# Probability tiles multiplied five units after their scores, masks loaded in pairs, constants as one array

### Which function is being tuned?

```python
def reference(x, ...):                       # x: (4, 4096, 1024)
    h = rmsnorm(x, attn_norm_g)
    hq, hf, hi, hg, aq, ak, av, gl = split(h @ w_in)
    y_hg = hgrn2_mix(hq, hf, hi, hg, lb, hg_out_norm_g) @ w_branch_hg    # chunkwise gated recurrence
    qh, kh = rmsnorm(aq, q_norm_g), rmsnorm(ak, k_norm_g)                # 8 heads of 128
    y_at = moba_attention(qh, kh, av, rel_bias_table) @ w_branch_attn
    merged = sigmoid(gl[0]) * y_hg + sigmoid(gl[1]) * y_at
    x = x + merged @ w_out
    h2 = rmsnorm(x, ffn_norm_g)
    return x + (silu(h2 @ w_ffn_gate) * (h2 @ w_ffn_up)) @ w_ffn_down

def moba_attention(q, k, v, rel_table):      # blocks of 256 keys
    kmean = mean of k over each block
    sel = top 3 fully past blocks of q . kmean
    p = softmax over own block (causal) and the selected blocks, with a bias by distance
    return p @ v
```

### What was edited?

- P tiles: six instead of four, four of them laid over the two tiles `rs3` (norm factors of the projection jobs, and scratch of `select`). `pv` runs five items behind `qk` instead of three, `mask_mul` two behind instead of one. The divide, transpose and copy of a finished query block move to fixed items, with one more item between divide and transpose. The exponential of a head's unit 0 now waits for `select` to have finished both halves.
- Masks: laid out in DRAM one row per masked unit, in order of use; two units per transfer (1 KB for each partition) into six slots of two, instead of one unit per transfer into eight. The write of the first half is two transfers instead of one, of the second four instead of one.
- The five VectorE operations of the recurrence's slot `T_ST` are spread over four slots.
- Constants: six small transfers (gains, recurrence gamma, validity mask, one row of the bias table) become one array of 128 x 284, laid out by the host and requested in their place behind x tile 3; `gB` is requested behind x tile 0 instead of ahead of it, the first bias table `Btf` behind tile 7 instead of tile 3.

```diff
+PVLAG = 5
+NCHUNK = 6
...
-    mask8 = ar.alloc([128, 8, 256], BF16)
+    mask_in = ar.alloc([128, NCHUNK, 2, 256], BF16)
...
-    rs3 = ar.two([128, 512], F32)
-    PT = [ar.alloc([128, 512], BF16) for _ in range(4)]
+    rs_pair = ar.alloc([128, 1024], F32)
+    rs3 = [rs_pair[:, 0:512], rs_pair[:, 512:1024]]
+    PT = [ar.alloc([128, 512], BF16) for _ in range(2)]
+    PT += [rs_pair.bitcast(BF16)[:, i * 512:(i + 1) * 512] for i in range(4)]
...
-        return s_ - 1 if s_ >= 1 and n == min(4, 2 * s_ + 1) else -1
+    FIRST = [s_ * (s_ + 1) for s_ in range(8)]
+    EVAC_AT = {FIRST[s_] + PVLAG: s_ - 1 for s_ in range(1, 8)}
+    TR_AT = {FIRST[s_] + PVLAG + 2: s_ - 1 for s_ in range(1, 8)}
+    COPY_AT = {FIRST[s_] + PVLAG + 3: s_ - 1 for s_ in range(1, 8)}
...
-                if x >= 3:
-                    pv(h, x - 3)
-                if tr_item(*UNITS[x]) >= 0:
-                    tr(8 * h + UNITS[x][0] - 1)
+                if x >= PVLAG:
+                    pv(h, x - PVLAG)
+                if x in TR_AT:
+                    tr(8 * h + TR_AT[x])
...
-                    for ui in (69, 70, 71):
+                    for ui in range(72 - PVLAG, 72):
...
+                if x == 0:
+                    act.wait_ge(S["g_m0"], 2 * h + 2)
...
-                if x - 1 in MASK_AT:
-                    mask_mul(h, x - 1)
-                if n == 3 and s_ >= 1:
-                    evac(8 * h + s_ - 1)
-                if x >= 1 and tr_item(*UNITS[x - 1]) >= 0:
-                    att_copy(8 * h + UNITS[x - 1][0] - 1)
+                if x - 2 in MASK_AT:
+                    mask_mul(h, x - 2)
+                if x in EVAC_AT:
+                    evac(8 * h + EVAC_AT[x])
+                if x in COPY_AT:
+                    att_copy(8 * h + COPY_AT[x])
...
+        k = grp(j, s_, T_ST + 1)
...
+        k = grp(j, s_, T_ST + 2)
...
+        k = grp(j, s_, T_ST + 3)
...
-        sp.dma_start(out=gB, in_=attn_g.partition_broadcast(128)).then_inc(S["gB_in"], 16)
...
+            if ti == 0:
+                sp.dma_start(out=gB, in_=attn_g.partition_broadcast(128)).then_inc(S["gB_in"], 16)
             if ti == 3:
-                sp.dma_start(out=gq_s, in_=qg.rearrange("o d -> d o")).then_inc(S["c_in"], 16)
-                sp.dma_start(out=gk_s, in_=kg.rearrange("o d -> d o")).then_inc(S["c_in"], 16)
-                sp.dma_start(out=hgain, in_=hgg.rearrange("o d -> d o")).then_inc(S["c_in"], 16)
-                sp.dma_start(out=lbraw, in_=lbg.rearrange("l (h p) -> p l h", p=128),
-                             allow_slow_non_contiguous=True).then_inc(S["c_in"], 16)
-                sp.dma_start(out=vm, in_=vm_in).then_inc(S["c_in"], 16)
-                sp.dma_start(out=b31, in_=relb[31:32, :].partition_broadcast(128)).then_inc(S["c_in"], 16)
+                sp.dma_start(out=cst, in_=cst_in).then_inc(S["c_in"], 16)
+            if ti == 7:
                 sp.dma_start(out=Btf, in_=btab_in[0].rearrange("p a b -> p (a b)")).then_inc(S["bt_in"], 16)
...
-                if NM * h + i >= 8:
-                    sp.wait_ge(S["a_mul"], NM * h + i - 7)
-                sp.dma_start(out=mask8[:, (NM * h + i) % 8, :],
-                             in_=mask_d[h, n:n + 1, s_ * 256:(s_ + 1) * 256].partition_broadcast(128)).then_inc(
-                                 S[f"mk_in{(NM * h + i) % 8}"], 16)
+                if c >= NCHUNK:
+                    sp.wait_ge(S["a_mul"], 2 * (c - NCHUNK + 1))
+                sp.dma_start(out=mask_in[:, c % NCHUNK, :, :].rearrange("p a t -> p (a t)"),
+                             in_=mask_d[r0:r0 + 2, :].rearrange("(o a) t -> o (a t)", o=1).partition_broadcast(128)).then_inc(
+                                 S[f"mk_in{c % NCHUNK}"], 16)
```

More of the change, by code:

```diff
@@ L103 @@
     "wq2_in wq_in wv_in fg_in0 fg_in1 fg_in2 fg_in3 fu_in0 fu_in1 fu_in2 fu_in3 mk_in0 mk_in1 mk_in2 "
[2 rows of a table removed]
+    "mk_in3 mk_in4 mk_in5 o_st0 o_st1 x1_st0 x1_st1 x1_st2 x1r_in0 x1r_in1 x_in0 x_in1 x_in2 x_in3 x_in4 "
+    "x_in5 x_in6 x_in7 xres_in0 xres_in1 xres_in2 "
 ).split()
@@ L118, in build_program @@
     w_in = din("w_in", [D, INC])
[L119 to L123, removed]
     w_bh = din("w_branch_hg", [D, D])
@@ L130, in build_program @@
     w_fd = din("w_ffn_down", [DFF, D])
-    vm_in = din("vmask", [128, 16, 16])
+    cst_in = din("cst", [128, 284])
     btab_in = din("btab", [H, 128, 2, 128])
@@ L150, in build_program @@
     identf = arena_t[:, 0:128]
-    mask_d = nc.dram_tensor("mask_d", [H, 16, NOWN], BF16).ap()
+    mask_d = nc.dram_tensor("mask_d", [H * 60, 256], BF16).ap()
     w_in_v = w_in.rearrange("(kt p) c -> p kt c", p=128)
@@ L208, in build_program @@
     w_end = ar.off
[L209 to L212, removed]
+    cst = ar.alloc([128, 284], F32)
+    gq_s, gk_s, hgain = cst[:, 0:1], cst[:, 1:2], cst[:, 2:3]
+    b31 = cst[:, 4:12]
+    lbraw = cst[:, 12:28].rearrange("p (l h) -> p l h", l=2)
+    vm = cst[:, 28:284].rearrange("p (i n) -> p i n", i=16)
     gm = rs3[0][:, 0:256].rearrange("p (i n) -> p i n", i=16)
@@ L221, in build_program @@
     att_tm = ar.two([128, 2, 128], BF16)
-    lbraw = ar.alloc([128, 2, H], F32)
     lb_s = ar.alloc([128, H], F32)
@@ L226, in build_program @@
     tmp8 = ar.alloc([128, H], F32)
-    hgain = ar.alloc([128, 1], F32)
     tri = ar.alloc([128, 128], BF16)
@@ L350, in build_program @@
     NM = len(MASKED)
-    def tr_item(s_, n):
-        return s_ - 1 if s_ >= 1 and n == min(4, 2 * s_ + 1) else -1
+    FIRST = [s_ * (s_ + 1) for s_ in range(8)]
+    EVAC_AT = {FIRST[s_] + PVLAG: s_ - 1 for s_ in range(1, 8)}
+    TR_AT = {FIRST[s_] + PVLAG + 2: s_ - 1 for s_ in range(1, 8)}
+    COPY_AT = {FIRST[s_] + PVLAG + 3: s_ - 1 for s_ in range(1, 8)}
     users = []
@@ L363, in build_program @@
             users.append(("u", 72 * h_ + x_))
-            if tr_item(*UNITS[x_]) >= 0:
-                users.append(("tr", 8 * h_ + UNITS[x_][0] - 1))
+            if x_ in TR_AT:
+                users.append(("tr", 8 * h_ + TR_AT[x_]))
             if x_ == 10:
@@ L509, in pv @@
             u, gs = 72 * h + ui, 8 * h + s_
-            P = PT[u % 4]
+            P = PT[u % 6]
             O = PS[3 + s_ % 2]
@@ L705, in act_attn @@
                 act.wait_ge(S["a_qk"], u + 1)
+                if x == 0:
+                    act.wait_ge(S["g_m0"], 2 * h + 2)
                 if n == 0 and s_ < 2:
-                    act.activation(out=PT[u % 4][:, 0:w], in_=PS[RB[("u", u)]][:, 0:w], func=AF.Exp,
+                    act.activation(out=PT[u % 6][:, 0:w], in_=PS[RB[("u", u)]][:, 0:w], func=AF.Exp,
                                    bias=vm[:, 0, 0:1]).then_inc(S["a_exp"], 1)
                 else:
-                    act.activation(out=PT[u % 4][:, 0:w], in_=PS[RB[("u", u)]][:, 0:w],
+                    act.activation(out=PT[u % 6][:, 0:w], in_=PS[RB[("u", u)]][:, 0:w],
                                    func=AF.Exp).then_inc(S["a_exp"], 1)
@@ L847, in mask_copy @@
             if half == 1:
-                dve.wait_ge(S["mk_out"], 16 * (2 * h + 1))
+                dve.wait_ge(S["mk_out"], 16 * (6 * h + 2))
             dve.tensor_copy(out=mask_out, in_=psb(bank)[0:16, 0:1024]).then_inc(S["g_mT"], 1)
@@ L852, in mask_mul @@
             i = NM * h + MASK_AT[x]
-            P = PT[(72 * h + x) % 4].rearrange("p (r t) -> p r t", r=2)
+            c = i // 2
+            P = PT[(72 * h + x) % 6].rearrange("p (r t) -> p r t", r=2)
             dve.wait_ge(S["a_exp"], 72 * h + x + 1)
-            dve.wait_ge(S[f"mk_in{i % 8}"], 16 * (i // 8 + 1))
-            dve.tensor_tensor(out=P, in0=P, in1=mask8[:, i % 8, :].unsqueeze(1).broadcast_to([128, 2, 256]),
+            if i % 2 == 0:
+                dve.wait_ge(S[f"mk_in{c % NCHUNK}"], 16 * (c // NCHUNK + 1))
+            dve.tensor_tensor(out=P, in0=P, in1=mask_in[:, c % NCHUNK, i % 2, :].unsqueeze(1).broadcast_to([128, 2, 256]),
                               op=ALU.mult).then_inc(S["a_mul"], 1)
@@ L889, in dve_attn @@
             else:
+                if x == 0 and h > 0:
+                    mask_mul(h - 1, 70)
                 if x == 1 and h > 0:
@@ L904, in dve_attn @@
             yield
+        mask_mul(7, 70)
         evac(63)
@@ L950, in dve_step @@
         if k >= 0:
-            nk2 = nk_t[:, 256:512].rearrange("p (c t) -> p c t", c=2)
             dve.wait_ge(S["h_sm"], 2 * k + 2)
@@ L956, in dve_step @@
                               op=ALU.add).then_inc(S["h_st"], 1)
+        nk2 = nk_t[:, 256:512].rearrange("p (c t) -> p c t", c=2)
+        k = grp(j, s_, T_ST + 1)
+        if k >= 0:
             dve.wait_ge(S["h_nk"], k + 1)
@@ L981, in dve_main @@
         att.upto(4 + LAG)
-        dve.wait_ge(S["c_in"], 96)
+        dve.wait_ge(S["c_in"], 16)
         dve.tensor_tensor(out=tmp8, in0=lbraw[:, 1, :], in1=lbraw[:, 0, :], op=ALU.subtract).then_inc(S["c_d"], 1)
@@ L1099, in pool_main @@
         pool.dma_start(out=Wq, in_=w_cols(C_AQ, 0)).then_inc(S["wq_in"], 16)
-        pool.wait_ge(S["c_in"], 96)
```

(30 more changed lines are left out.)

### What does the profiler show before the change?

The page is one execution under the profiler, slowest core; times in us unless marked ns, Lnnn a source line. Parts: engine busy times, 40 slices in busy tenths (PEclk is TensorE's granted clock), DMA queues, the critical chain, the costliest instruction groups (busy, mean ns, idle before and its releaser), DMA issues.

```text
span 2126.8 us, 45834 instructions; the slowest of 8 cores (2084.0 to 2126.8 us)
## 1 busy us (share of the span) xinstructions
PE 1828.5 (86%) x15283; PEld 1160.1 (55%) x15456; DVE 1101.3 (52%) x2604; ACT 1027.8 (48%) x1996; POOL 452.7 (21%) x661
## 2 busy tenths in 40 slices
PE   3668688888788698888888887799999999999999
PEld 2446466666566566656656656544444444444444
DVE  2565466756657656757757756522215443443111
ACT  4776466767666666766766666511114311111000
POOL 3232212222212212212212212322323111110000
PEclk9879899999999999999999999999999999999999
DMA  9313502402402503503403412633429377441233
GB/s 205 112 51 36 63 18 35 73 9 44 66 7 44 68 6 46 70 2 51 65 4 57 57 11 52 87 42 37 40 20 284 99 89 94 40 40 11 89 113 105
DMA packets 236499, 130.00 MB, mean 61 GB/s; under 512 B 150128, under 2 KB 218352, under 8 KB 236272
## 3 DMA queue, kind: packets, MB, share of 16 engines
q0 software_dynamic: 143984, 42.48, 19.7%
q1 hardware_dynamic: 92288, 84.60, 15.7%
HBM read 152.19 MB, written 17.30 MB: 80 GB/s over the span
## 4 chain that ended last, share of the span: by engine, by line
PE 60%; DVE 11%; issue 10%; ACT 9%; DMA 6%; SPq 2%; POOL 2%; DVEq 1%; ACTq 0%; another core or an unknown queue 0%; POOLq 0%
PE ps L1337 7%; PE ps L1356 7%; PE ps L1332 7%; DMA arena<-mask_d 5%; PE ps L437 4%; PE ps L464 4%; PE ps L588 3%; PE ps L1155 3%; PE ps L1168 3%; PE ps L1163 3%; PE ps L1159 3%; PE ps L526 2%; PE ps L1240 2%; ACT arena L710 2%; PE ps L443 2%
## 5 line engine op out<-in xcount | busy, mean ns | idle before, releaser
L710 ACT ACTIVATE arena<-ps 128x512 bf16<-128x512 f32 (+1 forms) x560 | 315.1, 592 | 189.6 <-PE ps L500 149.8
L856 DVE TENSOR_TENSOR arena<-arena 128x512 bf16<-128x512 bf16 x480 | 219.8, 470 | 143.1 <-ACT arena L710 81.1
L526 PE MATMUL ps<-arena 128*128 128x129 bf16 x2240 | 226.9, 225 | 63.0 <-DVE arena L856 61.5
L526 PEld LDWEIGHTS ps<-arena 128*128 128x128 bf16 x2240 | 169.0, 101 | 100.2 <-issue 85.6
L1035 POOL TENSOR_SCALAR arena<-arena 128x128 bf16<-128x128 f32 x256 | 105.1, 427 | 397.1 <-DVE arena L928 341.9
L492 PE MATMUL ps<-arena 128*128 128x256 bf16 x576 | 160.4, 279 | 18.3 <-DVE attT L871 12.5
L1366 ACT ACTIVATE arena<-ps 128x512 f32<-128x512 f32 x88 | 52.4, 597 | 247.8 <-PE ps L1332 247.8
L1332 PE MATMUL ps<-hT,arena 128*128 128x512 bf16 x692 | 166.3, 381 | 4.0 <-DVE ohgT L1377 3.3
L1337 PE MATMUL ps<-hT,arena 128*128 128x512 bf16 x688 | 165.4, 380 | 0.8
L588 PE MATMUL ps<-hT,arena 128*128 128x512 bf16 x465 | 140.2, 399 | 20.5 <-ACT hT L698 14.8
L636 PE MATMUL ps<-arena,hT 128*128 128x128 bf16 x2048 | 144.6, 221 | 1.4 <-DVE arena L934 0.9
(11 more groups left out here) (188 smaller groups left out, 3507.4 us busy)
## 6 DMA issues: line engine op xcount, KB each, us to landing
arena<-mask_d SPq DMA_DIRECT2D x480, 64.0 KB, 4.0
arena<-w_in POOLq DMA_DIRECT2D x72, 256.0 KB, 7.2
attT<-x_seq SPq DMA_DIRECT2D x16, 512.0 KB, 5.2
ohgT<-x_seq SPq DMA_DIRECT2D x16, 512.0 KB, 4.2
hT<-x_seq SPq DMA_DIRECT2D x16, 512.0 KB, 8.0
out<-hT SPq DMA_DIRECT2D x16, 512.0 KB, 6.9
hT<-out SPq DMA_DIRECT2D x32, 256.0 KB, 2.7
out<-hT SPq DMA_DIRECT2D x32, 256.0 KB, 2.0
```

Source lines behind the costliest of these rows:

```text
L526: mm = pe.matmul(O[:, qi * 130:qi * 130 + 129], P[:, c:c + 128], Vaug[:, 2 * n + r_, 0:129], start=(n == 0 and r_ == 0 and qi == 0), stop= ...
L710: act.activation(out=PT[u % 4][:, 0:w], in_=PS[RB[("u", u)]][:, 0:w], func=AF.Exp).then_inc(S["a_exp"], 1)
L856: dve.tensor_tensor(out=P, in0=P, in1=mask8[:, i % 8, :].unsqueeze(1).broadcast_to([128, 2, 256]), op=ALU.mult).then_inc(S["a_mul"], 1)
```

### What were the times without the change?

| what | value |
|---|---|
| time, median of 3 runs | 2135.94 us (2130.95 to 2150.33) |
| profiled execution: time, span | 2128.32 us, 2126.8 us |
| spans of the eight cores | 2084.0 to 2126.8 us |
| busy, share of span: TensorE (PE) | 1828.5 us, 86% |
| VectorE (DVE) | 1101.3 us, 52% |
| ScalarE (ACT) | 1027.8 us, 48% |
| GpSimd (POOL) | 452.7 us, 21% |
| chain that ended last, by engine | PE 60%, DVE 11%, issue 10%, ACT 9%, DMA 6% |

### What was expected?

The prediction took TensorE, busiest but partly idle through short hand-over distances, as bounding the interleaved stage. Gains of 45, 15 and 10 us less 18 and 4 gave 48 us off 2135.9, so 2088 us, range 2050 to 2116.

### What happened to the run time?

Faster: a run takes 3.7% less time than it did.

The changed kernel takes 2056.31 us (median of 4 runs, 2055.59 to 2057.92) against 2133.44 us before: a ratio of 0.9627, 95% interval 0.9571 to 0.9683. It is 77 us faster, inside the predicted range but 32 us beyond the predicted 2088. Ratios here, and in the experiments, leave out runs in which the cores of one or both dies showed a lower granted clock and took longer; that is why some are quoted beside single times instead of medians.

What follows compares the result with a forecast made beforehand.

Steps and rivals of the forecast that it cites:

- the same sum of 48 us: Whole kernel: 45 + 15 - 18 + 10 - 4 = 48 us off 2135.9, so 2088 us.
- the spread at nothing: Recurrence in the interleaved stage: spreading its operations was counted as nothing.
- Where the gain would come from: Interleaved stage: longer distance and fewer mask transfers take away most of TensorE's waits for mask multiplication and divide.
- 45 us of the 61.5 for the mask multiplication: TensorE ahead of the product with V: 45 of 61.5 us of waits ended by the mask multiplication go.
- 15 of the 28.0 for the transposes: Transpose of a finished block: 15 of the 28.0 us it waits for the divide go.
- A gain in waits alone: Interleaved stage: the terms, 48 us in sum, were all waits removed or added.
- 18 us handed back as waits for the exponential: Interleaved stage: part returns as waits for ScalarE's exponential, which keeps three banks; 18 us taken off the gain.
- The mask reads' 5% of the chain: Mask transfers: some 106 of 2126.8 us of chain, VectorE itself waiting 27.4 us; much taken as partly hidden.
- 10 us at the start: Start: one array replaces the constants' transfer holding SyncE's queue 8.2 us; x tile 4 comes sooner, 10 us gained.
- 4 us for the first exponential of each head: Unit 0's exponential waits for the selection: about 0.5 us in each of 8 heads, 4 us lost.
- the slower outcome: Unit 0's wait stops the pipeline 3.3 us per head, mask wait was hidden: 26 us, 2162 us; slower by over 1%: 0.04.

### Why was the prediction right in direction and short in size?

The main cause: the change took away two separate waits in the interleaved stage, VectorE's for the mask transfers (58.7 to 6.5 us) and TensorE's for the mask multiplication (61.5 to 8.2 us), and a third part of it gave some of the gain back. Against the kernel before, the paired mask reads alone brought 45 us (ratio 0.9789, interval 0.9752 to 0.9826) and the longer distances alone 33 to 53 us (two runs). Both together, without the spread of the recurrence's five VectorE operations, brought 110 us (0.9486, interval 0.9398 to 0.9575); the spread costs 30 us of that, and the new loads at the start change it by a few us at most. What is left is the measured 77 us, where 48 were forecast.

That the time, 2056.3 us, lies inside the forecast range of 2050 to 2116 us is in part luck. The range was set with the spread at nothing. With the five operations in one slot, where the spread is out of play, the same sum of 48 us stands against 110, and the time of 2026 us lies below the range: one error, of 30 us, covered half of another, of some 60.

- **Where the gain would come from: right.** The prediction took it from TensorE's waits for the mask multiplication and for the divided blocks. Inside the stage the idle time before the two groups fell from 63.0 to 8.7 us and from 45.8 to 22.6, and the stage ended at 1299.4 instead of 1373.3 us.
- **45 us of the 61.5 for the mask multiplication, 15 of the 28.0 for the transposes: too small.** They measured 54.3 and 23.2, with the spread in place. The 28.0 us came from a list of waits for 300 to 1300 us, while the stage began before it and ended after it: over the whole stage the waits for the divide were 40.2 us. A further 8.8 us (22.9 to 14.1) came off the transposes of the recurrence, which were not in the sum at all; over the eight cores these waits were 17.4 to 22.9 us before and 13.6 to 15.8 after. That this is so because VectorE does its instructions in order, so that what held up the mask multiplication held up the recurrence too, is argued from the program.
- **A gain in waits alone: incomplete.** The sum had only idle time in it. For the same matmuls TensorE was also busy for less time in the stage, 1079.1 us against 1088.0 on the slowest core before, where 109 matmul records are missing, and 1099.7 on a core with all of them; the granted clock there was 0.96 after and 0.95 before. So 9 to 21 us of the 73.9 us that the stage lost are not waits.
- **18 us handed back as waits for the exponential: right in size.** The scores took on 21.1 us of idle time, 17 of them ended by the exponential.
- **The mask reads' 5% of the chain, taken for a wait hidden in part: mis-sized.** The prediction booked masks and distance against one wait of 61.5 us. They act on two: with the distances alone VectorE still waited 62.5 us for mask transfers while TensorE waited only 14.5 us for the product of P and mask; with the masks alone TensorE still waited 40.1 us, and VectorE 86.2 for the exponential. Undoing the mask part cost 45 to 53 us, undoing the distances 64. Part of what the masks bring is that the cores come closer together: on the median of the eight cores undoing them cost 31 us.
- **10 us at the start: wrong.** The wait of 14.2 us that it was to shorten was for x tile 5, not tile 4 (issued at 16.1, landed at 29.7 us). Both came sooner, at 16.2 and 18.6 us, but in exchange for the weights: those of the first projection, requested at 3.5 us each time, landed at 37.0 us, against 18.5 before and 23.5 with the old start put back. So the projection waited 17.7 us for its weights instead of 14.8 us for x, and began at 37.2 us instead of 36.4. The DMA engines that both share were 95% busy in the first 60 us before, and 89% after. With the old start put back, the kernel took 2058.0 and 2060.2 us against 2056.3.
- **The recurrence's five VectorE operations, moved from one slot into four, counted as nothing: wrong.** With the five in one slot again the kernel took 2026 us, 30 us less; with the short distances the spread cost 29 us (0.9925 against 0.9789; these two also differ in their start). Two causes show in the trace and were not separated. One subtraction now starts 0.03 to 0.06 us behind a product on GpSimd in 60 of 64 steps, and in 44 of 64 it takes 0.96 us instead of 0.41. And the last of the five ends just ahead of the exponential that reads them, for which ScalarE now waits 31.0 us, where it waited for nothing. The Trainium skill's page "SBUF — State Buffer", section "Who interferes with whom", has it that a VectorE instruction with two SBUF inputs contends with a GpSimd instruction that reads SBUF, and that the ports they share are an exclusive lock. The trace agrees: in 60 of the 61 collisions one of the two took its usual time (0.41 or 0.73 us) and the other 0.3 to 0.55 us more, and with the five in one slot again, a product that read PSUM and SBUF beside the same GpSimd instruction kept its 0.41 us in all 60 steps in which the two met.
- **4 us for the first exponential of each head, which now waits for the whole selection of key blocks, and the slower outcome if that wait came to 3.3 us a head: neither came.** In front of the first exponential of each head ScalarE was idle for 7.8 us in all eight heads before, and for 9.4 us after; each time it was the scores that ended the wait, never the selection.

### What carries over to other kernels?

A pipeline that runs on several in-order engines can have several waits at once that all show in one group's idle time. Before booking two parts of a change against one wait, ask of each engine on the way what it waits for itself: here VectorE waited for a transfer and TensorE for VectorE, and each part cured only one of them. Moving operations "to spread them" is not free: look at what reads the last of them, in which slot, and what another engine starts at that moment. A list of waits belongs to its window; take the sum over the whole stage. And a time inside the range can hide two errors of opposite sign: only the kernels that undo one part each showed them here.

### What did the runs show of the hardware?

- The collision falls on one of the two. With the GpSimd product's start 0.03 to 0.06 us ahead in the profile, either VectorE's 128x256 f32 subtraction takes 0.96 us and the product 0.73 (43 times), or 0.41 and 1.03 to 1.14 us (17 times). The recorded starts do not tell which: both outcomes occur at the same distances.
- A mask read of two rows (128 KB, packets of 1 KB) took a median of 3.3 us from issue to landing, one of one row (64 KB, packets of 512 B) 4.0 us; the shortest took 2.8 and 1.6 us. There are half as many of the larger. The hardware queue's packets fell from 92,288 to 55,536, its bytes hardly (84.60 to 84.30 MB).
- The single reads also set the cores apart: in the three kernels with them the cores' spans lay 43 to 59 us apart in the profiled execution, in the five with paired reads 11 to 20 us.
